# Expert weights fetched by one index gather per slot, or by two: gate with up, and down

## The chip, the cores and the metric

The kernel runs on one Trainium2 chip, on all 8 of its cores, as one program. Each core takes half of one of four sequences (2048 tokens). The metric is the time of one execution on the device in microseconds, that of the slowest core. The profile shows one execution; its page is that of the core with the longest span. Engines: PE is TensorE (PEld its weight loads), DVE is VectorE, ACT is ScalarE, POOL is GpSimd, SP is SyncE.

## What is computed

A transformer-like block: a mixing layer (retention and a convolution branch), a layer norm, and a mixture of experts. The change lies in the mixture. The reference, cut to it:

```python
def _hier_moe(u, p):                       # u (4, 4096, 1024), 32 experts in 4 groups of 8, EXPERT_FF 512
    ...
    eid = grp_idx * EXPERTS_PER_GROUP + top_i          # two experts of the best group, per token
    combine = jnp.einsum('nk,nke->ne', top_w, jax.nn.one_hot(eid, N_EXPERTS, dtype=jnp.float32))
    for e in range(N_EXPERTS):
        h = jax.nn.silu(t @ p['w_exp_gate'][e]) * (t @ p['w_exp_up'][e])
        y = y + combine[:, e:e + 1] * (h @ p['w_exp_down'][e])
```

Behind it stand the residual and a second layer norm.

## The kernel before

The program is a row of stages, with a fence of all engines between them. In stages 2 and 3, beside other work, `conv_experts` on POOL's queue reads each expert's float32 weights and writes them as bfloat16 into one table in device memory, `we_s`: for each expert 128 rows, and in a row of 12288 elements (24 KB) the partition's gate part (0 to 4095), its up part (4096 to 8191) and its down part (8192 to 12287). Stage 3d computes the routing: it sorts the 4096 pairs of token and expert by expert, into tiles of 128 rows. A tile holds tokens of one expert only, so the last tile of an expert is mostly not full.

The last stage (stage 4, `p4_*`) does the experts. It goes through NS = 63 slots, a slot being a tile. `p4_tile` gives the tile of slot i: the tiles stand in four strips of 16, and slot i takes strip i % 4, place i // 4. Buffer i % 4 so belongs to a strip, whose neighbours are often of the same expert. Where they are, the index vector `widx` has been set out of bounds, the gather then moves nothing, and the weights of slot i - 4 in that buffer are used again. Slots behind the last filled tile fetch no weights either.

POOL issues for each slot, in program order (`p4_pool`): the gather of 128 token rows into `XG[i % 4]` (L1678); the gather of the expert's weights into `WE[i % 4]` (L1683), after a wait until down of slot i - 4 is done (`p_dn`); the scatter of the result of slot i - 4 (`p4_scatter`, L1663), after a wait for VectorE's result (`v_y`). All three go through POOL's DMA queue, and each adds 16 to a semaphore when it has landed, also when it moved no bytes.

TensorE does per slot (`p4_pe`): gate/up of slot i, 16 matmuls of 128x512 (L1736), after a wait for the gather of `WE` (`d_we`); the transposes of slot i + 1's tokens (L1724); down of slot i - 1, 8 matmuls (L1748); the transposes of slot i's hidden tile (L1763). ScalarE copies the transposed tokens and takes silu of the gate result; VectorE multiplies by up (`HB`), scales down's result into one of three buffers `Y` (waiting until the scatter of three slots ago has landed, `d_y`), and copies the transposed hidden tile (`HT`).

Behind the slots, from some 2760 us on, the results are read back, summed with their weights and normalised, 16 tiles of 128 tokens.

Of the kernel before, what the change touches and what calls it, by code (L numbers as in the profile page):

```python
# [9 lines left out]
BF16 = mybir.dt.bfloat16  # L10
# [3 lines left out]
D = 1024  # L14
# [10 lines left out]
NE = 32  # L25
FF = 512
# [26 lines left out]
SPT = 16  # L53
XROW = 8 * FF + 8 * FF + 4 * D
R_BADA = 0
# [42 lines left out]
def conv_experts(K, S, pool, ex):  # L98
    rows = K.we_d[ex * 128:(ex + 1) * 128, :]
    pool.dma_start(out=rows[:, 0:4096].rearrange("p (k c) -> p k c", k=8),  # L100
                   in_=K.w_eg[ex].rearrange("(k p) c -> p k c", p=128)).then_inc(S("d_conv"), 16)
    pool.dma_start(out=rows[:, 4096:8192].rearrange("p (k c) -> p k c", k=8),
                   in_=K.w_eu[ex].rearrange("(k p) c -> p k c", p=128)).then_inc(S("d_conv"), 16)
    pool.dma_start(out=rows[:, 8192:12288].rearrange("p (k c) -> p k c", k=4),
                   in_=K.w_ed[ex].rearrange("(k p) c -> p k c", p=128)).then_inc(S("d_conv"), 16)
# [1549 lines left out]
def p4_tile(i):  # L1655
    return (i % NSTR) * SPT + i // NSTR
# [11 lines left out]
def p4_pool(K, S, pool):  # L1668
    last = pool.to_reg(NE * 128 - 1)
    ylast = pool.to_reg(2 * T - 1)  # L1670
    pool.wait_ge(S("v_yi"), 4)
    pool.wait_ge(S("v_tok"), 2)
    pool.wait_ge(S("d_conv"), 48 * NE)
    for i in range(NS):
        tl = p4_tile(i)
        if i >= NSTR:
            pool.wait_ge(S("p_xt"), i - NSTR + 1)
        pool.indirect_dma_start(out=K.XG[i % NSTR][:], out_offset=None, in_=K.u2_d,  # L1678
                                in_offset=bass.IndirectOffsetOnAxis(ap=K.tidx[:, tl:tl + 1], axis=0)
                                ).then_inc(S("d_xg%d" % (i % NSTR)), 16)  # L1680
        if i >= NSTR:
            pool.wait_ge(S("p_dn"), 2 * (i - NSTR + 1))
        pool.indirect_dma_start(out=K.WE[i % NSTR][:], out_offset=None, in_=K.we_d,  # L1683
                                in_offset=bass.IndirectOffsetOnAxis(ap=K.widx[:, tl:tl + 1], axis=0),
                                bounds_check=last, oob_is_err=False
                                ).then_inc(S("d_we%d" % (i % NSTR)), 16)
        if i >= NSTR:
            p4_scatter(K, S, pool, i - NSTR, ylast)
    for i in range(NS - NSTR, NS):
        p4_scatter(K, S, pool, i, ylast)  # L1690
# [26 lines left out]
def p4_pe(K, S, pe):  # L1717
# [9 lines left out]
    def gate_up(i):  # L1727
        W = K.WE[i % NSTR]
        X = K.XT[i % 2]
        pe.wait_ge(S("d_we%d" % (i % NSTR)), 16 * (i // NSTR + 1))  # L1730
        pe.wait_ge(S("a_xt"), i + 1)
# [8 lines left out]
    def down(i):  # L1740
        W = K.WE[i % NSTR]
        pe.wait_ge(S("v_hT"), i + 1)
        for half in range(2):
            if i >= 1:
                pe.wait_ge(S("v_y"), 2 * (i - 1) + half + 1)
            for f in range(4):
                c0 = 8192 + f * 1024 + half * 512
                ins = pe.matmul(K.PS[2 + half][:], lhsT=K.HT[i % 2][:, f * 128:(f + 1) * 128], rhs=W[:, c0:c0 + 512],  # L1748
                                start=(f == 0), stop=(f == 3))
# [101 lines left out]
def build_program():  # L1851
# [41 lines left out]
    K.mod_d = nc.dram_tensor("mod_s", [1, 6 * D], F32).ap()  # L1893
    K.we_d = nc.dram_tensor("we_s", [NE * 128, XROW], BF16).ap()
    K.u2_d = nc.dram_tensor("u2_s", [T, D], BF16).ap()
# [4 lines left out]
    with es:  # L1900
# [250 lines left out]
        with contextlib.ExitStack() as p4:  # L2151
            K.WE = [sb("we%d" % i, [128, XROW], BF16, p4) for i in range(NSTR)]
            K.XG = [sb("xg%d" % i, [128, D], BF16, p4) for i in range(NSTR)]
# [159 lines left out]
```

## Time and profile before

| | us |
|---|---|
| median of 3 runs | 2921.9 |
| runs | 2917.79, 2921.90, 3019.23 |
| the profiled execution | 2919.4 |
| span of its slowest core (core 1) | 2918.3 |
| spans of its 8 cores | 2866.9 to 2918.3 |
| mean granted TensorE clock of the cores | 0.832 to 0.839 |
| TensorE busy, core 1 | 2011.8 (69%) |
| VectorE, ScalarE, GpSimd busy, core 1 | 1329.5, 981.5, 578.1 |

The page divides the span into 40 slices of 73 us; slices 31 to 37 are the expert stage. A line of the costliest groups reads: line, engine, operation, what is written from what, form and count, then busy time in us, mean ns of one, and the idle time just ahead of these instructions with what ended most of it. In the chain of waits a row is a piece of the chain that ended last, "issue" being time in which an engine waited for nothing that the profile shows. A row of windows has the stretch, its length, then for PE, PEld, DVE, ACT and POOL the busy time with the number of instructions, the granted TensorE clock (1.00 is 2.4 GHz, 0.50 is 1.2 GHz), the mean busy share of the core's 16 DMA engines, and the GB/s that they moved.

### The profile page before, as it was taken

The page shows a single profiled execution, that of the slowest core. Times are in us where ns is not written, and L with a number is a line of the kernel's source. Part 1 is how long each engine was busy: PE and PEld are TensorE (multiplying, and loading weights), DVE is VectorE, ACT ScalarE, POOL GpSimd, SP SyncE. Part 2 cuts the span into 40 slices and gives each one's busy share as a digit, 9 for nine tenths or more (in the row PEclk, how much of TensorE's full clock was granted, in tenths as well). Part 3 has the DMA queues.
Part 4 walks back from the last instruction along what each step waited for, and adds up shares of the span by engine and source line. Part 5 has one row for each costly group of instructions (what it writes and reads, how often), then busy time and mean ns, then how long its engine had stood idle before and what let it go on. Part 6 is the DMA issues. An engine that isn't in the chain of part 4 may idle for free.

```text
span 2918.3 us, 35425 instructions; the slowest of 8 cores (2866.9 to 2918.3 us)
## 1 busy us (share of the span) xinstructions
PE 2011.8 (69%) x9559; PEld 919.6 (32%) x9559; DVE 1329.5 (46%) x2446; ACT 981.5 (34%) x1870; POOL 578.1 (20%) x939
## 2 busy tenths in 40 slices
PE   4879387777878873598646898947733788777600
PEld 2434133333333331244212343424421344333200
DVE  4954255555555554234625321246673233222376
ACT  2951334433433342223985311113310122111122
POOL 0000123333333323210010020000001334333200
PEclk8989798999888886699868998967756899898855
DMA  8548977878789679849929699342206888988755
GB/s 167 158 93 139 160 86 88 109 100 105 90 107 118 77 96 116 102 52 109 118 53 132 108 126 127 65 125 101 98 33 209 254 267 236 273 272 230 275 209 187
DMA packets 252525, 406.33 MB, mean 139 GB/s; under 512 B 77359, under 2 KB 196811, under 8 KB 246060
## 3 DMA queue, kind: packets, MB, share of 16 engines
q0 software_dynamic: 208496, 297.61, 60.2%
q1 hardware_dynamic: 43838, 106.44, 12.5%
q8 instruction: 87, 1.43, 0.2%
q14 instruction: 104, 0.85, 0.1%
HBM read 587.48 MB, written 169.37 MB: 259 GB/s over the span
## 4 chain that ended last, share of the span: by engine, by line
PE 41%; DMA 18%; DVE 12%; issue 11%; ACT 11%; POOL 3%; POOLq 2%; DVEq 1%; ACTq 0%; SPq 0%
DMA sb_we<-we_s,sb_widx 10%; PE pp_ps L745 6%; PE pp_ps L1736 4%; PE pp_ps L1042 4%; PE pp_ps L757 3%; ACT sb_z L1107 3%; PE pp_ps L1352 3%; PE pp_ps L1256 3%; PE pp_ps L1262 2%; PE pp_ps L1367 2%; POOLq L91 2%; PE pp_ps L1748 2%; DMA sb_rb<-retT_s 2%; PE pp_ps L469 2%; ACT sb_tt L1402 2%
## 5 line engine op out<-in xcount | busy, mean ns | idle before, releaser
L1736 PE MATMUL pp_ps<-sb_we,sb_xt 128*128 128x512 bf16 x1008 | 270.6, 430 | 110.2 <-DMA sb_we<-we_s,sb_widx 109.9
L745 PE MATMUL pp_ps<-sb_wvg,sb_u_own 128*128 128x512 bf16 x1024 | 298.3, 444 | 41.2 <-DMA sb_wq<-w_in 41.1
L1817 DVE TENSOR_TENSOR sb_hb<-sb_sgm,pp_ps 128x512 bf16<-128x512 f32 x63 | 43.3, 687 | 339.7 <-PE pp_ps L1736 309.2
L1736 PEld LDWEIGHTS pp_ps<-sb_we,sb_xt 128*128 128x128 bf16 x1008 | 105.1, 108 | 252.2 <-issue 173.1
L745 PEld LDWEIGHTS pp_ps<-sb_wvg,sb_u_own 128*128 128x128 bf16 x1024 | 108.3, 110 | 178.8 <-issue 102.6
L1781 ACT ACTIVATE sb_sgm<-pp_ps 128x512 f32<-128x512 f32 x63 | 37.6, 597 | 299.8 <-PE pp_ps L1736 294.6
L1107 ACT ACTIVATE sb_z<-pp_ps,sb_cwp 32x512 bf16<-32x512 f32 x96 | 133.4, 1389 | 13.2 <-PE pp_ps L1067 10.8
L1042 PE MATMUL pp_ps<-sb_wvg,sb_u_own 128*128 128x512 bf16 x512 | 124.5, 387 | 11.4 <-DMA sb_bz<-b_in 11.4
L829 ACT ACTIVATE sb_r<-sb_ot,sb_rs 128x256 bf16<-128x256 f32 x128 | 64.9, 507 | 198.7 <-POOL sb_rs L642 198.6
L640 POOL TENSOR_SCALAR sb_rv<-sb_mv 128x1 f32<-128x1 f32 x128 | 28.4, 222 | 496.8 <-DVE sb_mv L939 496.8
L1303 DVE TENSOR_TENSOR sb_ga<-pp_ps,sb_ga 128x512 f32<-128x512 f32 x32 | 22.1, 691 | 226.7 <-PE pp_ps L1265 218.0
L1683 POOL DMA_INDIRECT sb_we<-we_s,sb_widx x63 | 63.1, 1001 | 297.7 <-PE pp_ps L1748 296.6
L1774 ACT ACTIVATE sb_xt<-pp_pse 128x1024 bf16<-128x1024 bf16 x63 | 64.5, 1024 | 166.8 <-PE pp_pse L1724 165.2
L1748 PE MATMUL pp_ps<-sb_we,sb_hT 128*128 128x512 bf16 x504 | 119.0, 379 | 1.2 <-DVE sb_hT L1823 1.2
L1067 PE MATMUL pp_ps<-sb_Z,sb_dg 128*128 128x512 bf16 x288 | 85.5, 458 | 41.1 <-ACT sb_z L1107 33.3
L1808 DVE TENSOR_TENSOR sb_y<-pp_ps,sb_gtf 128x512 f32<-128x512 f32 x126 | 87.0, 691 | 52.5 <-PE pp_ps L1748 50.3
L712 PE MATMUL pp_psb<-sb_cstb,sb_r 128*128 128x128 bf16 x256 | 37.7, 233 | 105.0 <-ACT sb_r L829 104.8
L1284 ACT ACTIVATE sb_ga<-pp_ps,sb_fm 128x512 f32<-128x512 f32 x32 | 22.0, 687 | 229.7 <-PE pp_ps L1256 229.6
L951 DVE CAST sb_vv<-pp_ps 128x256 bf16<-128x256 f32 x128 | 53.8, 420 | 96.2 <-PE pp_ps L746 95.2
L816 ACT ACTIVATE sb_L<-sb_Sl 128x256 bf16<-128x256 f32 x120 | 49.9, 416 | 133.6 <-DVE sb_Sl L903 133.6
L1367 PE MATMUL pp_ps<-sb_wr,sb_tt 128*128 128x36 f32 x256 | 57.0, 404 | 52.7 <-ACT sb_tt L1402 52.7
L924 DVE SCALAR_TENSOR_TENSOR sb_T_<-pp_ps,sb_fm,sb_coso 128x512 f32<-128x512 f32 x64 | 48.0, 751 | 91.0 <-ACT sb_qb L853 91.0
(353 smaller groups left out, 4277.2 us busy)
## 6 DMA issues: line engine op xcount, KB each, us to landing
we_s<-w_exp_gate POOLq DMA_DIRECT2D x32, 1024.0 KB, 24.1
we_s<-w_exp_up POOLq DMA_DIRECT2D x32, 1024.0 KB, 32.3
we_s<-w_exp_down POOLq DMA_DIRECT2D x32, 1024.0 KB, 39.4
sb_rb<-retT_s SPq DMA_DIRECT2D x8, 2048.0 KB, 33.2
sb_yg<-y_s SPq DMA_DIRECT2D x32, 512.0 KB, 6.5
sb_wvg<-w_in POOLq DMA_DIRECT2D x24, 512.0 KB, 19.2
sb_xt<-xa SPq DMA_DIRECT2D x18, 512.0 KB, 4.8
sb_xt<-xo SPq DMA_DIRECT2D x16, 512.0 KB, 4.1
```

The costliest lines, as they stand in the source:

```text
L745: pe.matmul(pv[:], lhsT=K.u_own[:, k, c * 128:(c + 1) * 128], rhs=W["wvg"][:, k, :], start=(k == 0), stop=False)
L757: ins = pe.matmul(K.PSQ[:], lhsT=wt[:, k, :], rhs=K.u_own[:, k, blk * 512:(blk + 1) * 512], start=(k == 0), stop=(k == 7))
L829: act.activation(K.R16[b % 2][:], K.OT[b % 2][:], AF.Copy, scale=K.RS[b % 2][:, 0:1]).then_inc(S("a_r16"), 1)
L1042: pe.matmul(pz[:], lhsT=K.u_own[:, k, nb * 512:(nb + 1) * 512].rearrange("p (n f) -> p n f", f=4)[:, :, p], rhs=wz[:, k, :], start=(k == 0 ...
L1067: ins = pe.matmul(pc[:], lhsT=K.DG[:, g % DGR, x * 128:(x + 1) * 128], rhs=K.Z[:, g, x:x + ZN], start=(x == 0), stop=(x == 8))
L1107: act.activation(p3a_out(K, g, q), K.PS[g % 6][32 * q:32 * q + 32, :], AF.Identity, bias=K.cwp[32 * q:32 * q + 32, 36 * NG + g:36 * NG + g ...
L1256: ins = pe.matmul(K.PS[4 + q][:], lhsT=W["wg"][:, k, q * 128:(q + 1) * 128], rhs=K.u_own[:, k, bs], start=(k == 0), stop=(k == 7))
L1352: pe.matmul(K.PS[half][:], lhsT=K.comb[:, k, ts_], rhs=K.wmo[:, k, hs], start=(k == 0), stop=False)
L1367: ins = pe.matmul(K.PS[4 + tile % 2][:, 0:36], lhsT=K.T32[tile % 2][:, dt, :], rhs=K.wr32[:, dt, :], start=(dt == 0), stop=(dt == 7))
L1736: ins = pe.matmul(K.PS[j][:], lhsT=X[:, k * 128:(k + 1) * 128], rhs=W[:, j * 4096 + k * 512:j * 4096 + (k + 1) * 512], start=(k == 0), sto ...
L1748: ins = pe.matmul(K.PS[2 + half][:], lhsT=K.HT[i % 2][:, f * 128:(f + 1) * 128], rhs=W[:, c0:c0 + 512], start=(f == 0), stop=(f == 3))
L1808: v.tensor_tensor(K.Y[i % 3][:, half * 512:(half + 1) * 512], K.PS[2 + half][:], K.gtf[:, half * 512:(half + 1) * 512], ALU.mult).then_inc ...
```

## The change

The table `we_s` becomes two: `wgu_s` with gate and up (8192 elements in a row, 16 KB) and `wdn_s` with down (4096 elements, 8 KB). The four buffers `WE` become four of `WGU` and four of `WDN`, of the same size together. A slot's weights are fetched by two gathers with the same indices. That of gate and up waits until gate/up of slot i - 4 is done (`p_gu`) and not for its down; that of down waits for down of slot i - 4, as the whole did before, and stands in POOL's order one slot later, behind the gate/up gather of slot i + 1. The scatter stays behind the down gather, and so moves a slot later too. On TensorE gate/up waits for `d_wgu`, and down has a wait of its own for `d_wdn`.

```diff
--- before.py
+++ after.py
...
 def conv_experts(K, S, pool, ex):
-    rows = K.we_d[ex * 128:(ex + 1) * 128, :]
+    rows = K.wgu_d[ex * 128:(ex + 1) * 128, :]
...
-    pool.dma_start(out=rows[:, 8192:12288].rearrange("p (k c) -> p k c", k=4),
+    pool.dma_start(out=K.wdn_d[ex * 128:(ex + 1) * 128, :].rearrange("p (k c) -> p k c", k=4),
...
-    for i in range(NS):
-        tl = p4_tile(i)
-        if i >= NSTR:
-            pool.wait_ge(S("p_xt"), i - NSTR + 1)
-        pool.indirect_dma_start(out=K.XG[i % NSTR][:], out_offset=None, in_=K.u2_d,
-                                in_offset=bass.IndirectOffsetOnAxis(ap=K.tidx[:, tl:tl + 1], axis=0)
-                                ).then_inc(S("d_xg%d" % (i % NSTR)), 16)
-        if i >= NSTR:
-            pool.wait_ge(S("p_dn"), 2 * (i - NSTR + 1))
-        pool.indirect_dma_start(out=K.WE[i % NSTR][:], out_offset=None, in_=K.we_d,
-                                in_offset=bass.IndirectOffsetOnAxis(ap=K.widx[:, tl:tl + 1], axis=0),
-                                bounds_check=last, oob_is_err=False
-                                ).then_inc(S("d_we%d" % (i % NSTR)), 16)
-        if i >= NSTR:
-            p4_scatter(K, S, pool, i - NSTR, ylast)
+    for i in range(NS + 1):
+        if i < NS:
+            tl = p4_tile(i)
+            if i >= NSTR:
+                pool.wait_ge(S("p_xt"), i - NSTR + 1)
+            pool.indirect_dma_start(out=K.XG[i % NSTR][:], out_offset=None, in_=K.u2_d,
+                                    in_offset=bass.IndirectOffsetOnAxis(ap=K.tidx[:, tl:tl + 1], axis=0)
+                                    ).then_inc(S("d_xg%d" % (i % NSTR)), 16)
+            if i >= NSTR:
+                pool.wait_ge(S("p_gu"), 2 * (i - NSTR + 1))
+            pool.indirect_dma_start(out=K.WGU[i % NSTR][:], out_offset=None, in_=K.wgu_d,
+                                    in_offset=bass.IndirectOffsetOnAxis(ap=K.widx[:, tl:tl + 1], axis=0),
+                                    bounds_check=last, oob_is_err=False
+                                    ).then_inc(S("d_wgu%d" % (i % NSTR)), 16)
+        if i >= 1:
+            n = i - 1
+            tl = p4_tile(n)
+            if n >= NSTR:
+                pool.wait_ge(S("p_dn"), 2 * (n - NSTR + 1))
+            pool.indirect_dma_start(out=K.WDN[n % NSTR][:], out_offset=None, in_=K.wdn_d,
+                                    in_offset=bass.IndirectOffsetOnAxis(ap=K.widx[:, tl:tl + 1], axis=0),
+                                    bounds_check=last, oob_is_err=False
+                                    ).then_inc(S("d_wdn%d" % (n % NSTR)), 16)
+            if n >= NSTR:
+                p4_scatter(K, S, pool, n - NSTR, ylast)
...
     def gate_up(i):
-        W = K.WE[i % NSTR]
+        W = K.WGU[i % NSTR]
         X = K.XT[i % 2]
-        pe.wait_ge(S("d_we%d" % (i % NSTR)), 16 * (i // NSTR + 1))
+        pe.wait_ge(S("d_wgu%d" % (i % NSTR)), 16 * (i // NSTR + 1))
...
     def down(i):
-        W = K.WE[i % NSTR]
+        W = K.WDN[i % NSTR]
+        pe.wait_ge(S("d_wdn%d" % (i % NSTR)), 16 * (i // NSTR + 1))
         pe.wait_ge(S("v_hT"), i + 1)
...
-    K.we_d = nc.dram_tensor("we_s", [NE * 128, XROW], BF16).ap()
+    K.wgu_d = nc.dram_tensor("wgu_s", [NE * 128, 8 * D], BF16).ap()
+    K.wdn_d = nc.dram_tensor("wdn_s", [NE * 128, 4 * D], BF16).ap()
...
-            K.WE = [sb("we%d" % i, [128, XROW], BF16, p4) for i in range(NSTR)]
+            K.WGU = [sb("wgu%d" % i, [128, 8 * D], BF16, p4) for i in range(NSTR)]
+            K.WDN = [sb("wdn%d" % i, [128, 4 * D], BF16, p4) for i in range(NSTR)]
```

POOL's DMA issues in the expert stage, with buffer numbers, two slots from its middle (`xg` are tokens, `we`, `wgu` and `wdn` weights, `y_s` the results). Before:

```order
L1678 DMA sb_xg0<-u2_s,sb_tidx 128x1024
L1683 DMA sb_we0<-we_s,sb_widx 128x12288
L1663 DMA y_s<-sb_y1,sb_yidx 4096x1024
L1678 DMA sb_xg1<-u2_s,sb_tidx 128x1024
L1683 DMA sb_we1<-we_s,sb_widx 128x12288
L1663 DMA y_s<-sb_y2,sb_yidx 4096x1024
```

And now:

```order
L1678 DMA sb_xg0<-u2_s,sb_tidx 128x1024
L1683 DMA sb_wgu0<-wgu_s,sb_widx 128x8192
L1692 DMA sb_wdn3<-wdn_s,sb_widx 128x4096
L1662 DMA y_s<-sb_y0,sb_yidx 4096x1024
L1678 DMA sb_xg1<-u2_s,sb_tidx 128x1024
L1683 DMA sb_wgu1<-wgu_s,sb_widx 128x8192
L1692 DMA sb_wdn0<-wdn_s,sb_widx 128x4096
L1662 DMA y_s<-sb_y1,sb_yidx 4096x1024
```

Between the gathers of tokens stand now two weight gathers, the second of them for the slot before (buffer 3 behind buffer 0), and the scatter follows that one.

TensorE in the same stage, a slot near its end, with the names of the semaphores waited for (the program uses semaphores again under other stages' names, so a name only tells one from another). Before:

```order
L1736 MATMUL pp_ps0<-sb_we0,sb_xt_0 128x512 [waits s_a_rT,s_a_xt,s_v_h]
L1736 MATMUL pp_ps0<-sb_we0,sb_xt_0 128x512 x7
L1736 MATMUL pp_ps1<-sb_we0,sb_xt_0 128x512 x8
L1724 MATMUL pp_pse0<-sb_cstb,sb_xg1 128x128 [waits s_d_retT,s_a_xt]
L1724 MATMUL pp_pse0<-sb_cstb,sb_xg1 128x128 x7
L1748 MATMUL pp_ps2<-sb_we3,sb_hT1 128x512 [waits s_v_hT,s_v_un]
L1748 MATMUL pp_ps2<-sb_we3,sb_hT1 128x512 x3
```

And now:

```order
L1745 MATMUL pp_ps0<-sb_wgu0,sb_xt_0 128x512 [waits s_a_rT,s_a_xt,s_v_h]
L1745 MATMUL pp_ps0<-sb_wgu0,sb_xt_0 128x512 x7
L1745 MATMUL pp_ps1<-sb_wgu0,sb_xt_0 128x512 x8
L1733 MATMUL pp_pse0<-sb_cstb,sb_xg1 128x128 [waits s_d_retT,s_a_xt]
L1733 MATMUL pp_pse0<-sb_cstb,sb_xg1 128x128 x7
L1758 MATMUL pp_ps2<-sb_wdn3,sb_hT1 128x512 [waits s_v_sm,s_v_hT,s_a_li]
L1758 MATMUL pp_ps2<-sb_wdn3,sb_hT1 128x512 x3
```

The order is the same. The first matmul of down (the sixth row) had waits for the hidden tile and for VectorE's results; it has a third one now, for its own weights.

## Rows read from the trace of the kernel before

**Rows 1.** The cores: span from first to last instruction, granted TensorE clock.

```profile
core 0: 2908.0 us, clock 0.834
core 1: 2918.3 us, clock 0.832
```

**Rows 2.** The page's costliest groups, slowest core (columns: see above).

```profile
L1736 PE MATMUL pp_ps<-sb_we,sb_xt 128*128 128x512 bf16 x1008 | 270.6, 430 | 110.2 <-DMA sb_we<-we_s,sb_widx 109.9
...
L1683 POOL DMA_INDIRECT sb_we<-we_s,sb_widx x63 | 63.1, 1001 | 297.7 <-PE pp_ps L1748 296.6
```

**Rows 3.** Windows, core 1, expert stage: length, busy per engine (count), clock, DMA share, GB/s.

```profile
2213.00:2750.00 537.00, 415.11 (x2253) 199.57 (x2254) 148.10 (x247) 103.42 (x127) 185.62 (x187) 0.88 0.88 264
```

**Rows 4.** The chain of waits, 2684 to 2700 us: start us, us, what.

```profile
2684.45 6.00 PE pp_ps L1736 x16
...
2692.62 0.22 PE pp_pse L1763 x4
2692.85 3.45 PE pp_ps L1736 x16
2696.30 0.45 PE pp_pse L1724 x8
2696.75 1.74 PE pp_ps L1748 x8
...
2699.24 14.27 DMA sb_we<-we_s,sb_widx
```

**Rows 5.** The instructions in order of time, POOL: start us, us, engine, line, operation.

```profile
2700.51 1.02 POOL L1663 DMA_INDIRECT y_s<-sb_y,sb_yidx  x1 [0.27 <-issue]
```

**Rows 6.** Windows, core 1: the seven stretches with a low DMA share.

```profile
2290.00:2310.00 20.00, 17.44 (x92) 8.30 (x93) 4.80 (x8) 3.84 (x5) 6.90 (x8) 0.83 0.63 190
2350.00:2360.00 10.00, 10.00 (x62) 5.12 (x61) 3.67 (x6) 2.65 (x3) 2.99 (x3) 0.93 0.46 130
2380.00:2390.00 10.00, 10.00 (x43) 4.32 (x44) 2.40 (x4) 1.62 (x2) 0.95 (x2) 0.72 0.63 117
2410.00:2430.00 20.00, 19.54 (x124) 10.13 (x123) 7.47 (x13) 5.27 (x7) 10.54 (x11) 1.00 0.68 211
2500.00:2510.00 10.00, 9.91 (x44) 4.38 (x45) 2.31 (x4) 1.62 (x2) 0.95 (x1) 0.75 0.48 94
2610.00:2630.00 20.00, 16.07 (x84) 7.67 (x85) 4.81 (x8) 3.76 (x5) 6.57 (x7) 0.83 0.59 131
2680.00:2700.00 20.00, 15.55 (x79) 7.31 (x80) 4.95 (x9) 3.24 (x4) 6.46 (x7) 0.83 0.52 121
```

**Rows 7.** Windows, core 0: its four stretches with a low DMA share.

```profile
2290.00:2320.00 30.00, 27.72 (x172) 14.24 (x171) 10.94 (x19) 7.08 (x9) 14.47 (x15) 1.00 0.54 145
2330.00:2350.00 20.00, 17.68 (x88) 8.30 (x89) 4.80 (x8) 3.84 (x5) 7.00 (x8) 0.83 0.65 177
2390.00:2410.00 20.00, 18.61 (x103) 9.11 (x104) 5.62 (x10) 4.86 (x6) 8.16 (x9) 0.91 0.50 117
2680.00:2690.00 10.00, 10.00 (x57) 4.97 (x56) 2.67 (x5) 2.22 (x3) 2.74 (x3) 0.88 0.52 130
```

**Rows 8.** Windows, core 1: stretches at full DMA share.

```profile
2511.00:2550.00 39.00, 28.31 (x145) 13.13 (x144) 9.61 (x16) 6.41 (x8) 13.28 (x14) 0.87 0.99 303
2636.00:2683.00 47.00, 31.88 (x169) 14.98 (x166) 12.01 (x20) 7.51 (x9) 15.96 (x17) 0.85 0.99 279
2702.00:2740.00 38.00, 30.97 (x174) 15.07 (x173) 12.00 (x20) 7.55 (x10) 12.74 (x13) 0.92 0.99 334
2219.00:2290.00 71.00, 39.26 (x180) 17.46 (x180) 10.78 (x18) 10.41 (x12) 13.99 (x15) 0.74 0.99 311
2730.00:2740.00 10.00, 8.00 (x40) 3.60 (x39) 2.40 (x4) 1.67 (x3) 0.99 (x1) 0.85 1.02 435
```

**Rows 9.** The chain of waits, at the stage's end: the last scatter.

```profile
2755.97 3.29 DMA y_s<-sb_y,sb_yidx
```

More of the change, by code:

```diff
@@ L53 @@
 SPT = 16
-XROW = 8 * FF + 8 * FF + 4 * D
 R_BADA = 0
@@ L1746, in down @@
             for f in range(4):
-                c0 = 8192 + f * 1024 + half * 512
+                c0 = f * 1024 + half * 512
                 ins = pe.matmul(K.PS[2 + half][:], lhsT=K.HT[i % 2][:, f * 128:(f + 1) * 128], rhs=W[:, c0:c0 + 512],
```

## The prediction

> **What bounds the kernel now.** I read the cores first: core 1 is the slowest and core 0 is 10.3 us behind it [rows 1], so what core 0 gains counts as well. Then the page's list of costliest groups: its first entry is the gate/up matmul of the expert stage (L1736), and the idle time ahead of it, 110.2 us, is a wait for the gathered weights `sb_we` [rows 2]. The change touches that stage alone in its order, so the rest is read as fixed: the stage runs from about 2213 to 2750 us on core 1, 537 us of 2918.3.
>
> In those 537 us the DMA engines are busy for a share of 0.88 and TensorE for 415 us [rows 3]. So a slot (one tile of 128 tokens with its expert) costs 537 / 63 = 8.5 us, while a slot that waits for no weights takes 3.45 (gate/up) + 0.45 (transposes) + 1.74 (down) + 0.22 (transposes) = 5.86 us of TensorE [rows 4]. 63 x 5.86 is only 369 us. The stage is bound by bytes: 264 GB/s x 537 us is 141.8 MB, and over long stretches in which the engines never rest (share 0.99) the rate is 279 to 334 GB/s, some 306 weighted by length [rows 8]; at 306 the bytes would need 463 us. What lies between is the missing share: 0.12 x 537 = 64 us.
>
> Where is it missing? In places where no gather is outstanding. A gather of `WE` is issued when down of slot i-4 has ended; a slot whose expert is already in its buffer moves no bytes. Where two or three such slots follow each other, everything outstanding lands, and the next gather that does move bytes is issued only when TensorE has worked down to it. The chain of waits shows one case: TensorE starts on a gather's weights at 2684.45, runs through two slots, and at 2698.5 a down ends and lets the next one go, which is 14.27 us on its way [rows 4]. Meanwhile the share from 2680 to 2700 is 0.52 [rows 6].
>
> **What the change does to this, part by part.**
>
> *Earlier release.* Gate/up of slot i now waits on POOL for gate/up of slot i-4 alone. In the case above that ended at 2684.45 + 6.00 = 2690.45, and down of the same slot at 2696.75 + 1.74 = 2698.49: 8.0 us later, since one whole slot lies between them in TensorE's order (second order extract). So two thirds of a load (gate and up, 8192 of 12288 columns) can start up to 8.0 us earlier wherever the queue was dry. The last third starts when it did before; it finds the queue busy with the first two.
>
> What this fills: core 1 has seven stretches with a share of 0.68 or less [rows 6]. Their missing parts are 7.4, 5.4, 3.7, 6.4, 5.2, 8.2 and 9.6 us (length x (1 - share)). No gap can shrink by over 8.0, so 44.1 us can be filled. On core 0 there are four [rows 7]: 13.8, 7.0, 10.0 and 4.8; cut at 8.0 they give 27.8. Shallower dips I leave out.
>
> *What a filled microsecond is worth.* Not a whole one. The same queue at full share moved 279 GB/s in one stretch and 334 in another, and 435 for 10 us near the stage's end [rows 8]: a busy DMA engine is not one at its peak, and how fast it goes depends on what else is drawing. All cores fill their gaps at once. Bounds: 0 (the memory gives what it gives, every filled gap is paid back by slower transfers) and 1. I choose 2/3, nearer to 1, as the mean rate at full share (306) is well under the 435 that was reached. Core 1: 44.1 x 2/3 = 29.4 us; core 0: 18.5 us. The Trainium skill, HBM Reference, section Specifications, gives two cores that share a memory about 716 GB/s; the stage's 264 per core is 528 per pair if all read alike, so by that page the factor would be nearer 1. No run here has shown it, and the sum doesn't use it.
>
> *The first load.* Gate and up of slot 0 land when two thirds of the bytes have come, so TensorE starts some 4 us earlier. The queue is full from then on (share 0.99 to 2290 [rows 8]), so this changes no end: 0.
>
> *63 more gathers on POOL.* Each costs 1.00 us and 0.27 behind it [rows 5]. POOL then needs 4 x 1.28 = 5.1 us per slot against TensorE's 5.86, and it waits 296.6 us in the stage now [rows 2]. It fits, barely: after down(i-6) it must issue the down gather, the scatter and the next token gather (3.8 us) before gate/up(i-4) ends, 0.22 + 3.45 us later. Up to 0.2 us of each 8.0 is lost; 0 in the sum. Were POOL over 5.86, each excess would come 63 times.
>
> *The added completion of a load.* 34 loads of core 1's 63 slots move bytes (537 us x 264 GB/s less 63 token tiles and 4096 result rows, over 3.15 MB). The split makes 34 more transfers. Below: nothing, as in the stretch of 39 us at 0.99 [rows 8] POOL issued 14 gathers and scatters and the engines never rested. Above: a scatter of 0.5 MB alone in the queue took 3.29 us to land [rows 9], of which 1.7 us is its bytes at 306 GB/s, so 1.6 us x 34 = 54 us if nothing overlaps. I take 3 us, close to the lower end, since the stretch is this very queue under load.
>
> *Moved waits on TensorE.* Down(i) now has its own wait. Its weights stand in the queue right behind gate/up of slot i+1, which TensorE must do first; that takes 3.45 to 6.00 us [rows 4], and 1.05 MB take 3.4 us at 306 GB/s. Covered: 0; uncovered it is 3.4 us, and held up behind it are slot i's result on VectorE and the release of the down buffer. *Moved scatter:* the scatter of slot i-4 goes out one gate/up gather later than now. VectorE's result of slot i-1 waits for its buffer, so where TensorE has caught up with the queue, down(i) comes up to about 3.3 us after the weights it needs. The queue has the next gather by then, so its cover is the transfer of that gather, over 7 us; 0. *The rest:* the bytes, the matmuls and the converting copies ahead of the stage stay the same: 0. Only the row pitch of the tables changes.
>
> **Sum.** Core 1: 2918.3 - 29.4 + 3 = 2891.9. Core 0: 2908.0 - 18.5 + 3 = 2892.5, now level with it. The profiled execution took 2919.4, 1.1 over its span, and the median of the runs shown is 2.5 above that: 2892.5 + 3.6 = 2896. That is 0.9% less.
>
> **The rivals.** *A, the gap isn't what costs (no change).* All cores draw from shared memory; what one fills, the others lose, factor 0: 2908.0 + 3 on core 0, 2921 on core 1, so about 2925. For it: rates at full share that differ by a fifth between stretches. Against it: 435 GB/s in one window. *B, full worth.* Factor 1: core 0 2908.0 - 27.8 + 3 + 3.6 = 2887; this is also where the page above leads. Were the cap of 8.0 too low where gaps are two (the 30 us stretch of core 0), some 6 less; with the shallow dips filled too, 3 more. *C, the fixed cost of a transfer (slower).* If each of the 34 added transfers leaves the queue empty for its landing, 1.6 us x 34 = 54 us: 2896 - 3 + 54 = 2947; with factor 0 on top core 1 makes 2918.3 + 54 + 3.6 = 2976. It decides from 18.5 / 34 = 0.5 us per added transfer on core 0. Against it stands the share of 0.99. The Trainium skill, DMA: Bandwidth & Descriptors, section Anatomy of one DMA, states a fixed cost of about 2.0 us for each such DMA beside its bytes; unhidden, that is 68 us by an estimate from that page, and 2961 in place of 2896. The trace has its transfers overlapped, and so speaks against taking it 34 times. *D, the moved waits bite.* If down's weights or the late scatter hold TensorE at every load by 3.4 us and the queue runs dry behind it, as much is lost as won: 2915 to 2925; for it, POOL's order puts them later; against it, the cover above.
>
> **How the numbers follow.** Forecast 0.52 (2890 to 2906), B 0.14, A and D together 0.24, C 0.10. Predicted 2896. The range takes in the forecast, B, A and D: 2873 to 2928. The bound of 2%, about what a measurement of this kernel can tell from no change, is 58 us: under 2863 needs the whole missing share of 64 us back on core 1, and as much on the others, 0.03; over 2980 needs C with factor 0 and transfers that also get slower, 0.05; between them 0.92.
>
> **What would show it.** After: the stage's DMA share at 0.93 or more and its length some 18 to 30 us less on each core; the stretches of rows 6 gone or half as deep; the wait of gate/up for its weights under 110 us; at full share a rate not under 280 GB/s (if it falls, A). A new wait of down for `wdn` under 20 us in all (if over 60, D). POOL idle ahead of the gate/up gather still positive in most slots. Wrong would be: the same length with a share near 1 (A), a share that stays at 0.88 with more dips (C or D), or a change ahead of 2213, where I expect none.

## The result and the profile after

The changed kernel takes 2917.1 us (median of 20 runs) against 2931.5 us for the kernel before (20 runs on the same chips); the ratio is 0.9955, 95% interval 0.9933 to 0.9976. That is 13 us less, where 26 were forecast. A few executions of either kernel are some per cent longer, with a lower granted clock on the cores of one die; they are in the medians, but all ratios here leave them out.

The cores that answer to [rows 1]:

```profile
core 0: 2910.4 us, clock 0.837
core 1: 2913.3 us, clock 0.838
```

Core 1 is 5 us shorter and core 0 is 2 us longer, where 26.4 and 15.5 us less were forecast.

The windows of the whole expert stage, core 1 and core 0 (they answer to [rows 3]; length, PE, PEld, DVE, ACT, POOL, clock, DMA share, GB/s), each with a long stretch inside it (to [rows 8]):

```profile
2223.00:2749.00 526.00, 410.51 (x2268) 198.17 (x2268) 147.31 (x252) 102.99 (x127) 250.52 (x251) 0.92 0.97 271
2270.00:2600.00 330.00, 269.37 (x1512) 131.07 (x1512) 96.57 (x165) 67.87 (x84) 166.52 (x168) 0.94 1.00 273
```

```profile
2207.00:2749.00 542.00, 415.78 (x2268) 198.76 (x2268) 146.57 (x252) 103.14 (x127) 250.53 (x251) 0.90 0.95 269
2260.00:2600.00 340.00, 261.46 (x1420) 124.30 (x1421) 90.39 (x158) 63.67 (x79) 157.15 (x158) 0.91 0.98 273
```

The gaps are filled: the share is 0.97 where it was 0.88. But for 330 us at a share of 1.00 core 1 moves 273 GB/s, where the full stretches of before gave 306 in the mean. Cut into 40 slices, the stage's DMA share on core 1 (tenths, 9 is 90% or more) before and after:

```profile
DMA  9999994979597887989996999999984999939992
```

```profile
DMA  9999999999999999999999999999986999999994
```

The gaps have gone and most of the time has stayed. Over the 8 cores the stage, from the first token gather's issue to the last scatter's, took 537.0 us in the mean before (share 0.853, 263 GB/s) and 527.6 us after (0.944, 268 GB/s). Within one execution the cores' stages differ by up to 28 us (519 to 547 before), so below I use means over cores, and the timed ratio beside them. Each kernel was profiled once, so how far such a mean varies from one execution to another isn't known.

The chain of waits on core 1 shows the transfers of a full queue (it answers to [rows 4]):

```profile
2558.07 21.82 DMA y_s<-sb_y,sb_yidx
...
2584.62 30.73 DMA sb_wgu<-wgu_s,sb_widx
...
2615.69 5.04 PE pp_ps L1745 x16
...
2622.35 7.71 another core or an unknown queue
...
2657.15 26.20 DMA sb_xg<-u_s,sb_tidx
```

A load's two thirds are 30.73 us on their way where the whole load took 14.27 [rows 4]: it stands behind others now, and the chain runs through scatters and token gathers too.

The costliest groups of the page after, which answer to [rows 2]:

```profile
L1745 PE MATMUL pp_ps<-sb_wgu,sb_xt 128*128 128x512 bf16 x1008 | 253.4, 409 | 62.6 <-DMA sb_wgu<-wgu_s,sb_widx 57.7
L1818 DVE TENSOR_TENSOR sb_y<-pp_ps,sb_gtf 128x512 f32<-128x512 f32 x126 | 83.4, 688 | 184.6 <-DMA y_s<-sb_y,sb_yidx 125.1
...
L1758 PE MATMUL pp_ps<-sb_wdn,sb_hT 128*128 128x512 bf16 x504 | 124.7, 392 | 2.6 <-DVE sb_hT L1833 2.6
```

And the waits of core 1 in the stage, by total (engine, what it was about to do, what it waited for: us, times, longest):

```profile
DVE sb_y L1818 <- DMA y_s<-sb_y,sb_yidx: 125.1, 24, 12.1
...
POOL y_s L1662 <- DVE sb_y L1818: 84.8, 20, 10.1
...
PE pp_ps L1745 <- DMA sb_wgu<-wgu_s,sb_widx: 57.7, 20, 6.2
POOL sb_wdn L1692 <- PE pp_ps L1758: 56.9, 33, 5.3
...
POOL sb_wgu L1683 <- PE pp_ps L1745: 38.8, 10, 7.7
...
PE pp_pse L1733 <- DMA sb_xg<-u_s,sb_tidx: 36.0, 14, 12.7
ACT sb_sgm L1791 <- remote: 28.8, 4, 7.8
```

Gate/up's wait for weights has halved (109.9 to 57.7 us; the next section shows that the earlier release isn't what did it), down waits for no weights at all, POOL is busy for 250.5 of 526 us. New are a wait of VectorE for the scatter of three slots ago, which takes long to land in a queue that is always full, a wait of TensorE for tokens, and waits for "remote", something that the profile can't name; none of these stood in the trace before by more than 14.5 us. So two suspects are in view: the transfers themselves got slower (A), or the new wait for a result buffer took the gain (a form of D).

### The profile page after: what moved, and what is told of

Read it like the earlier page. It is cut to its first block, busy times and chain, and to the rows that moved or that the text cites. A ratio compares the mean times of both kernels' runs of the same rounds, so it can differ in the third digit from the quotient of the medians.

```text
span 2913.3 us, 35610 instructions; the slowest of 8 cores (2874.0 to 2913.3 us)
## 1 busy us (share of the span) xinstructions
PE 1998.4 (69%) x9559; PEld 911.7 (31%) x9559; DVE 1325.1 (45%) x2446; ACT 979.7 (34%) x1870; POOL 641.8 (22%) x1002
## 4 chain that ended last, share of the span: by engine, by line
PE 40%; DMA 16%; DVE 12%; ACT 11%; issue 11%; POOL 4%; POOLq 2%; another core or an unknown queue 2%; DVEq 1%; ACTq 0%; SPq 0%
PE pp_ps L744 6%; DMA sb_xg<-u_s,sb_tidx 4%; PE pp_ps L1041 4%; PE pp_ps L756 3%; PE pp_ps L1255 3%; ACT sb_z L1106 3%; DMA y_s<-sb_y,sb_yidx 3%; PE pp_ps L1261 3%; DMA sb_wgu<-wgu_s,sb_widx 3%; PE pp_ps L1351 3%; PE pp_ps L1745 3%; POOLq L90 2%; PE pp_ps L1366 2%; PE pp_ps L468 2%
## 5 line engine op out<-in xcount | busy, mean ns | idle before, releaser
L1745 PE MATMUL pp_ps<-sb_wgu,sb_xt 128*128 128x512 bf16 x1008 | 253.4, 409 | 62.6 <-DMA sb_wgu<-wgu_s,sb_widx 57.7
L1745 PEld LDWEIGHTS pp_ps<-sb_wgu,sb_xt 128*128 128x128 bf16 x1008 | 101.3, 104 | 190.7 <-issue 100.9
L1758 PE MATMUL pp_ps<-sb_wdn,sb_hT 128*128 128x512 bf16 x504 | 124.7, 392 | 2.6 <-DVE sb_hT L1833 2.6
L1066 PE MATMUL pp_ps<-sb_Z,sb_dg 128*128 128x512 bf16 x288 | 85.4, 458 | 41.1 <-ACT sb_z L1106 33.3
L1662 POOL DMA_INDIRECT y_s<-sb_y,sb_yidx x63 | 64.8, 1029 | 113.5 <-DVE sb_y L1818 87.2
```

What stands on the lines that cost most here:

```text
L1066: ins = pe.matmul(pc[:], lhsT=K.DG[:, g % DGR, x * 128:(x + 1) * 128], rhs=K.Z[:, g, x:x + ZN], start=(x == 0), stop=(x == 8))
L1745: ins = pe.matmul(K.PS[j][:], lhsT=X[:, k * 128:(k + 1) * 128], rhs=W[:, j * 4096 + k * 512:j * 4096 + (k + 1) * 512], start=(k == 0), sto ...
```

## The experiments

### The split alone

Two tables, two gathers, but both issued together after the wait for down of slot i - 4, and the scatter where it was:

```diff
-                pool.wait_ge(S("p_gu"), 2 * (i - NSTR + 1))
+            pool.wait_ge(S("p_dn"), 2 * (i - NSTR + 1))
...
-        if i >= 1:
-            n = i - 1
...
+        pool.indirect_dma_start(out=K.WDN[i % NSTR][:], out_offset=None, in_=K.wdn_d,
```

> The changed kernel's two tables, two buffers and two gathers, but both gathers of slot i are issued together and wait for down of slot i-4 as before, and the scatter of slot i-4 stands right behind them. So the split alone, without the earlier release and without the later scatter. Theory M (memory shared by the cores: the DMA engines' time in the stage is set by how fast memory answers, the split itself costs nothing): within 0.2% of before, DMA share of the stage again 0.84 to 0.88, 260 GB/s. Theory S (the split costs: a second completion per load, shorter rows or another row pitch, and it ate half of the gain): 8 to 15 us slower than before, with fewer GB/s at full share. Theory W (the moved scatter and down's own wait ate it): as M, within 0.2%, and VectorE's wait for y_s near 0.

Measured: ratio 0.998 (0.9943 to 1.0017), stage 536.6 us in the mean, as before (537.0). The added gathers and completions cost at most some 5 us (the upper end, 1.0017) and, by the middle of the interval, nothing. Rival C with its 54 us is out; 3 us, as in the sum, can't be told from 0. (The Trainium skill, DMA: Bandwidth & Descriptors, Anatomy of one DMA, states about 2.0 us of fixed cost per DMA; the time shows none of it here, where other transfers are under way.) The stage's mean (536.6 against 527.6 us) says that the gain came with the earlier release, or with the later places of the down gather and the scatter, which no run parts from it. The timed ratios (0.998 and 0.9955) overlap and don't show this by themselves.

Two things of the changed kernel are there already, without any earlier release. The first is TensorE's waits on core 1:

```profile
PE pp_ps L1739 <- DMA sb_wgu<-wgu_s,sb_widx: 64.4, 20, 5.0
PE pp_pse L1727 <- DMA sb_xg<-u_s,sb_tidx: 46.3, 26, 11.8
```

In the mean of the 8 cores the wait for gate/up's weights is 107 us before, 61 with the split alone and 68 after the change; the wait for tokens is 13, 40 and 36 us. So the wait for weights was halved by the split, which put part of it on the tokens and didn't make the stage shorter. The second is the DMA share: 0.853 before, 0.878 here, in a stage of the same length. The queue's own row on core 1 (packets, MB, share of 16 engines over 526 us):

```profile
q0 software_dynamic: 32112, 140.08, 88.3%
```

It has 32112 packets in place of some 23040 for the same bytes. Share times length, the time for which this queue keeps an engine busy, is 449 us before and 462 us here in the mean of the cores. About 13 us of what the changed kernel's share seems to fill are thus the split's own.

### Five result buffers

The changed kernel with `Y` five times instead of three, its waits and the final wait adapted:

```diff
-            if i >= 3:
-                v.wait_ge(S("d_y%d" % (i % 3)), 16 * (i // 3))
+            if i >= 5:
+                v.wait_ge(S("d_y%d" % (i % 5)), 16 * (i // 5))
```

> The changed kernel with five result buffers Y in place of three, so that VectorE need not wait until the scatter of three slots ago has landed. In the changed kernel that wait is 125 us in 24 pieces on core 1. Theory W: this wait holds TensorE's down and with it the release of buffers, so 8 to 15 us less than the changed kernel. Theory M and theory S: the queue is full anyway (share 0.97 on core 1), the wait only moves to the gathered weights; within 0.2% of the changed kernel (0.9955 of before), the wait for y_s gone, that for the weights back.

Measured: 0.9949 (0.9901 to 0.9997), stage 522.3 us in the mean. VectorE no longer waits for a scatter, and TensorE waits for weights and tokens about as long as with three buffers (57.7 and 36.0 us; core 1):

```profile
PE pp_ps L1745 <- DMA sb_wgu<-wgu_s,sb_widx: 68.1, 24, 6.3
PE pp_pse L1733 <- DMA sb_xg<-u_s,sb_tidx: 41.8, 19, 10.9
```

The wait of 125 us is gone, and 2 us of time with it (0.9955 to 0.9949): nearly all of it lay beside the wait for bytes. The interval is 14 us wide to either side and the stage's mean is 5 us less, so a few us may have been there; the 8 to 15 us of theory W are not borne out, though the time alone doesn't exclude them. That leaves the transfers as what got slower.

### The neighbour's draw taken away

In both kernels the odd cores fetch expert weights only for the first slot of each strip (so they use the wrong experts' weights afterwards; the even cores do all their work):

```diff
+    v.tensor_scalar(r4[:, :, 1:SPT], r4[:, :, 1:SPT], K.cst[:, C_SEL:C_SEL + 1], None, ALU.max).then_inc(S("v_rep"), 1)
```

> The kernel before, but on the odd cores (the second half of each sequence) every slot after the first of its strip fetches no weights and uses those of the first again, so that their result is not the right one: 4 loads in place of 32 to 34. The even cores do all their work. Theory M: the even cores' rate at full DMA share rises from some 306 to over 350 GB/s, their stage gets 30 us or more shorter. Theory S and theory W: the even cores' stage stays within 5 us of 547.0 (core 0), 534.5 (core 2), 519.1 (core 4), 542.6 (core 6).

> The changed kernel with the same edit: weights for the first slot of each strip only, on the odd cores, whose result is then not the right one. Theory M: with the other cores out of the way, the earlier release is worth on the even cores nearly what the gaps hold, 20 us or more against the same edit of the kernel before, where with all cores drawing it was 4.8, 3.9, -4.3 and 13.4 us (cores 0, 2, 4, 6). Theory S and theory W: the gain is as small as with all cores, under 10 us on their mean.

The stage on core 4 (window rows as above): the kernel before as it is, then with the odd cores' weights left out, then the changed kernel with them left out. On cores 0 to 3 of the last the clock was 0.80 to 0.81 in this execution, so only 4 and 6 are read.

```profile
2187.00:2706.00 519.00, 402.60 (x2226) 197.99 (x2268) 151.41 (x252) 103.35 (x127) 187.35 (x189) 0.91 0.87 275
```

```profile
2208.00:2692.00 484.00, 396.60 (x2226) 196.94 (x2268) 151.30 (x252) 103.43 (x127) 187.65 (x188) 0.92 0.82 295
```

```profile
2185.00:2628.00 443.00, 384.46 (x2226) 192.43 (x2268) 148.84 (x252) 102.59 (x127) 250.10 (x251) 0.96 0.91 322
```

The even cores' stage falls from 535.8 to 482.0 us in the kernel before although their own transfers are the same, and the change is then worth 42 us (485.2 to 443.2 on cores 4 and 6). When the neighbour doesn't draw, a filled gap is paid nearly in full. That rests on one profile of each kernel and on two cores.

### Whose draw it is

The kernel before with both cores of every second pair (2, 3, 6, 7) fetching no weights beyond the first slots:

```diff
+        cst[:, C_IDL] = b % 2
...
+    v.tensor_scalar(r4[:, :, 1:SPT], r4[:, :, 1:SPT], K.cst[:, C_IDL:C_IDL + 1], None, ALU.max).then_inc(S("v_rep"), 1)
```

> The kernel before, but cores 2, 3, 6 and 7 (two of the four pairs) fetch weights only for the first slot of each strip, so that their result is not the right one; cores 0, 1, 4 and 5 do all their work. Theory M with memory shared by a pair: those four stay where they were, stages of 547.0, 543.8, 519.1 and 539.7 us within 8 us. Rival, memory or a path shared by more than a pair: their stages shorten by 20 us or more, as those of the even cores did (by 64.5, 59.6, 34.6 and 56.6 us) when the odd ones fetched nothing.

Measured: the cores that draw, 0, 1, 4 and 5, took 551.9, 535.4, 555.0 and 553.7 us, where they took 547.0, 543.8, 519.1 and 539.7 before. None got shorter by 20 us or more, as the rival had it; but only cores 0 and 1 stayed within 8 us or near it. Core 5 took 14 us more and core 4 took 36 more, and why stays open. With the odd cores' run above, this leaves cores 1 and 5 as the one that core 0 shares with: its partner is odd, and it is not among the quiet ones. I take it to be the neighbour, core 1; no run parts the two.

### Padding rows that fetch nothing

About half of the 128 rows of a mean tile are padding, and `tidx` holds 0 there: each of them reads token 0. Here (`rt_rep` is 1 in a padding row) their index lies out of bounds from the second slot of each strip on, so they move nothing. First in the kernel before, then in the changed one:

```diff
-    v.scalar_tensor_tensor(out=K.tidx[:], in0=K.PS[2][:, 64:128], scalar=128.0, in1=K.rt_eid[:], op0=ALU.mult,
-                           op1=ALU.add).then_inc(S("v_tok"), 1)
+    v.tensor_scalar_mul(po, K.rt_rep[:], 4096.0).then_inc(S("v_po"), 1)
...
-                                in_offset=bass.IndirectOffsetOnAxis(ap=K.tidx[:, tl:tl + 1], axis=0)
+                                in_offset=bass.IndirectOffsetOnAxis(ap=K.tidx[:, tl:tl + 1], axis=0),
+                                bounds_check=tlast, oob_is_err=False
```

> The kernel before with the same skipped rows. Theory M: the bytes are saved here as well, but the queue runs dry more often, so less than in the changed kernel: 20 to 28 us under before, 0.990 to 0.993. Rival: under 8 us.

> The changed kernel, and in the token gathers the rows behind a tile's last token are skipped (index out of bounds, from the second slot of each strip on), where before they fetched token 0 again: some 3900 of the 8064 rows of 2 KB, 8.0 MB of 142 MB that a core's queue moves in the stage. The result stays the reference's. Theory M (the stage is bound by what memory gives to all cores together): time follows bytes, 8.0 MB at 268 GB/s is 30 us less than the changed kernel, some 2885 us, 0.985 of before. Rival: the stage is bound by something that does not count bytes (completions, late reactions of the engines, the chain of slots): under 10 us less than the changed kernel.

Measured: 0.9836 (0.973 to 0.9942) and 0.9673 (0.9571 to 0.9775); the stage 510.7 and 459.2 us in the mean. The queue moved 7.6 MB less per core in the mean (8.0 were estimated), some 25 us at 300 GB/s, and the stage got 26 and 68 us shorter. Both ratios lie below what was expected (0.990 to 0.993, and 0.985), though the interval of the first reaches 0.994. Either the change is worth more once fewer bytes are wanted, or the padding rows cost something beside their bytes. All of them read one row of memory.

### The same rows, spread

The number and size of all transfers as in the original, but a padding row reads the token of its partition's number instead of token 0:

```diff
+    v.tensor_scalar(po, K.rt_rep[:], K.cst[:, C_P:C_P + 1], None, ALU.mult).then_inc(S("v_po"), 1)
+    v.wait_ge(S("v_po"), 1)
+    v.scalar_tensor_tensor(out=po, in0=K.PS[2][:, 64:128], scalar=128.0, in1=po, op0=ALU.mult,
+                           op1=ALU.add).then_inc(S("v_po"), 1)
+    v.wait_ge(S("v_po"), 2)
+    v.tensor_tensor(K.tidx[:], po, K.rt_eid[:], ALU.add).then_inc(S("v_tok"), 1)
```

> The same edit on the kernel before: padding rows fetch tokens 0 to 127 by their partition, same bytes and transfers. Theory H: the stage falls from 537 us (mean of the cores) toward the 511 us of the run without padding rows, but not to it, since the 8.0 MB are moved: 515 to 530 us, ratio 0.985 to 0.995. Theory N: no change, ratio 1.0. With both kernels free of the shared row, H says that the change is worth about 30 to 50 us (ratio of the two runs 0.98 to 0.99) where it was worth 13 us; N says 13 us again.

> The changed kernel, with one edit: the padding rows of a slot's token gather (about half of the 128 rows) no longer all fetch token 0, each fetches the token whose number is its partition (0 to 127). Number and size of all transfers stay as they are, the results too. Theory H (the padding rows are slow because they all read one row of memory, and hold the other queues up with it): the stage falls from the 528 us (mean of the cores) of the changed kernel nearly as far as without the padding rows (459 us), less what their 8.0 MB cost at about 290 GB/s (28 us), so to about 485 us, 0.975 to 0.982 of the kernel before, and the 4096-byte packets of the gathering queue take near 180 ns in the mean, as without the padding, instead of 290. Theory N (only their number and bytes count): stage 528 us, 0.9955 of the kernel before, packets at 290 ns.

Measured: 0.9892 (0.9842 to 0.9942) and 0.9796 (0.975 to 0.9842); stage 505.1 and 471.8 us. Theory N is out: nothing in the transfers but the address of the padding rows has changed, and both kernels are faster. It is theory H's direction, and both ratios lie in its ranges; the stages came out shorter than it said (515 to 530, and 485). In the second profile the granted clock on cores 6 and 7 was 0.79 in the stage; without these two cores the means are 506.2 and 468.4 us. The change is now worth 28 us (0.9796 against 0.9892) where it was worth 13. The two intervals touch at 0.9842, so 28 against 13 is not far outside the noise by time alone; the pair without padding rows (0.9836 and 0.9673, 48 us) says the same.

The queue's own row for the stage on core 1 (packets, MB, share of 16 engines), of the kernel before in 544 us and of the spread one in 515 us:

```profile
q0 software_dynamic: 23036, 140.05, 85.6%
```

```profile
q0 software_dynamic: 23040, 140.06, 78.1%
```

The same packets kept an engine busy for 0.856 x 544 = 466 us with the shared row and for 0.781 x 515 = 402 us without. For the changed kernel the row is

```profile
q0 software_dynamic: 32112, 140.08, 95.3%
```

```profile
q0 software_dynamic: 32112, 140.08, 88.7%
```

in 526 and 478 us: 501 against 424 us. The change by itself raised that time from 466 to 501 us for the same bytes; with the row spread it goes from 402 to 424. In the mean of the 8 cores it is 449 to 488 us with the shared row and 398 to 412 with the row spread, and the second rise, of 14 us, is no more than the split alone made. (The 290 and 180 ns per 4096-byte packet of the expectation can't be read from these rows; over all packets of the queue they give 250 and 211 ns.)

Why many reads of one row are slow, and whether they hold up the others or only take long themselves, no run shows.

### Both taken away

The changed kernel with the rows spread and the odd cores without weights. The 478 us in the expectation is a slip: the even cores of the spread kernel took 473.4 us in the mean.

> The changed kernel with padding rows spread over tokens 0 to 127, and with the odd cores fetching expert weights only in the first slot of each strip (their results are then wrong; the even cores' are not). It puts the two edits together that each made the stage shorter alone: the even cores took 443 us with the neighbour idle and the shared row, 478 us (mean of cores 0, 2, 4, 6 without 4: 483) with the row spread and the neighbour drawing. If both work on one resource, the memory that a pair of cores shares, then with the neighbour idle there is slack and the spreading adds little: even cores 425 to 445 us. If the shared row costs each core time of its own, whatever the neighbour does, the two add: 443 - (528 - 472) = about 390 us, down to the 401 to 410 us that an odd core needs without its weights. The odd cores, which fetch few weights but all token rows, took 401 to 410 us with the shared row; they stay there if TensorE bounds them.

The even cores took 410.4, 418.3, 482.8 and 436.7 us, so neither expectation was met on all of them. Core 0 and core 4:

```profile
2206.00:2616.00 410.00, 373.16 (x2226) 191.22 (x2268) 149.76 (x252) 103.42 (x127) 250.40 (x251) 0.97 0.92 356
```

```profile
2202.00:2685.00 483.00, 403.41 (x2268) 197.42 (x2268) 149.06 (x252) 102.54 (x127) 251.24 (x251) 0.91 0.82 296
```

On cores 0 and 2 the edits add in part: 414 us in the mean, against 443 us with the shared row (cores 4 and 6 of the changed kernel with the quiet neighbour). That is 29 of the 53 us that it would be if they added in full, so the row costs something with a quiet neighbour too, but less than with a busy one. Cores 4 and 6 did not get there. Core 5, an odd one, which moves 99 GB/s, took 488 us, where it took 402 in the kernel before with the same draw. Its waits:

```profile
ACT sb_sgm L1798 <- remote: 68.0, 8, 10.7
ACT sb_xt L1791 <- remote: 65.7, 18, 5.2
...
DVE sb_hb L1834 <- remote: 52.4, 10, 7.1
```

The trace names no releaser for these: an instruction starts up to 10.7 us (12.4 with the split alone) after what it needs was done by every record there is. Such waits stand mostly on the four cores of one die per execution (0 to 3 after the change: 48 to 152 us in the stage; 4 to 7 with the split alone: 127 to 245; here 110 to 280 on cores 4 to 7, 0 to 8 on the others; an exception is the changed kernel with the quiet neighbour, with 103 to 146 us on cores 4 to 7 and 19 and 25 on two of the other die), in every kernel with four transfers per slot on POOL's queue, and in none of the five traced here with three.

### A fourth transfer that moves nothing

The kernel before with one more gather per slot, all of whose indices are out of bounds:

```diff
+        pool.indirect_dma_start(out=K.DM[i % NSTR][:], out_offset=None, in_=K.u2_d,
+                                in_offset=bass.IndirectOffsetOnAxis(ap=K.oidx[:, tl:tl + 1], axis=0),
+                                bounds_check=ulast, oob_is_err=False
```

> The kernel before with one more gather per slot on POOL that moves nothing (all its indices out of bounds), into a buffer of its own, between the weight gather and the scatter. So 63 more issues and completions, without any other part of the change. In the traces of the split kernels the engines of one die react late at times (a transposed hidden tile is copied 1 us and more after its matmuls, 20 times on core 1 of the changed kernel), in those of the kernels with one gather never. Theory: it is the number of transfers on the queue that does this: such late copies appear here too, time within 0.3% of before. Rival: it belongs to the two weight gathers or to chance: none here. If an empty gather costs queue time, the price of 63 shows: over 5 us.

Measured: 1.0001 (0.9955 to 1.0048). The nameless waits come up here too, 51 to 102 us on cores 4 to 7, so it is the fourth transfer and not the split tables that goes with them. The time shows no cost, to within 14 us; the stage of this one profile is 548.5 us in the mean, 11.5 more than before (550 and 547 us on the two dies, 543 and 531 before). So "over 5 us" is neither shown nor excluded. What the nameless waits wait for stays open.

### The best version

The changed kernel without padding rows, and with five result buffers:

> The changed kernel whose padding rows fetch nothing, and with five result buffers instead of three. Without the padding rows the transfer queues are no longer full all the time (DMA share 0.83 to 0.94 in the run without the buffers), so VectorE's wait for an earlier scatter may now count: if it does, the stage falls below 459 us (mean of the cores) by up to 10 us, 0.962 to 0.966 of the kernel before. If the wait lies beside the waits for weights, as it did with the padding rows, the ratio is that of the run without the buffers, 0.967.

Measured: 0.9745 (0.9673 to 0.9817), 2854.3 us against 2926.0, and neither 0.962 to 0.966 nor 0.967. The intervals of this version and of the one with three buffers (0.9673, 0.9571 to 0.9775) overlap, so the buffers show no gain; either beats the kernel before by some 70 us or more and the changed one by some 60 or more. Cores 0 to 3, with 113 to 155 us of nameless waits, took 475 us for the stage; cores 4 to 7, with none, 436. With three buffers it was the other die: cores 4 to 7 with 124 to 228 us of them took 471 us, cores 0 to 3 with hardly any 447. That the waits are the cause isn't shown: before the change, with no such waits, the dies differed by 12 us too.

## Why the prediction was half right

The kernel was predicted at 2896 us, 0.9% less; it is 0.45% less. The measured 2917.1 us lies in the stated range only because that took in A and D.

**The bound** was read as bytes. It is the transfers, rightly, but not their bytes alone: the even cores' stage fell by 54 us when only the neighbour's draw went, and the mean of all cores of the kernel before by 32 us when only the address of the padding rows changed.

**The gaps and their filling** were right. Forecast were 44.1 us filled on core 1 and 27.8 on core 0. The missing share went from 0.13 x 544 to 0.03 x 526 on core 1, 55 us filled, and from 0.12 x 547 to 0.05 x 542 on core 0, 39 us. The surplus of 11 us on each need not be the shallow dips that I left out: the split alone brings both cores to a share of 0.90, which counts as 18 and 11 us filled, without an earlier release. Of the signs, a share "at 0.93 or more" came true (0.944 in the mean of cores), and so did "the wait of gate/up for its weights under 110 us", though by the split alone. A stage "some 18 to 30 us less on each core" came true on three of the 8 (18, 18 and 22 us); the others range from 13 us less to 4 us more.

**The factor 2/3 failed.** It is the step "What a filled microsecond is worth". Mean of the 8 cores:

| kernels compared | filled us | stage shorter by | factor |
|---|---|---|---|
| before and changed | 79.2 - 29.7 = 49.5 | 9.5 | 0.19 |
| both with the padding rows spread | 97.2 - 50.1 = 47.1 | 33.3 | 0.71 |
| both with the neighbour quiet (cores 4, 6) | 89.8 - 44.3 = 45.5 | 42.0 | 0.92 |

Filled is the stage's length times (1 - share), before less after; each row is one profile of each kernel. (Without cores 6 and 7, with their low clock, the second row's factor is 0.77.) Some 13 us of the filled time are the split's own; counted from the split alone, the first row is 36 us filled and 9 us shorter, a factor of 0.25, far from 2/3 still.

I had taken the factor from rates that differed between stretches and chosen the upper side, because one window showed 435 GB/s. What the runs put in its place: two things make a busy DMA engine slow, the draw of the pair's other core and the reads of one shared row, and filling the gaps is paid back where both are there. The time for which the queue keeps an engine busy rises by 39 us with both (449 to 488), by 14 with the row spread (398 to 412) and by 8 with the neighbour quiet (383 to 391, cores 4 and 6).

The rule I had written down for this caught it: "at full share a rate not under 280 GB/s (if it falls, A)". It is 273 on both cores over more than 300 us. So A, with its factor 0, was nearer than 2/3, though not in full. Once the row is spread the change is worth 28 us (0.9892 to 0.9796), about the 26 forecast; that the number is then met is luck in part, as the shared row stood in no term of the sum. Which tiles had padding was not looked at ahead of the change, and no run shows whether that is why the rate differed between stretches.

**The rate of a pair.** Before, two cores drew 527 GB/s together; with the rows spread, the changed kernel's cores 4 and 5 drew 322 + 313 = 635, the most that any pair here reached in its stage. The Trainium skill, HBM Reference, Specifications, gives 716 GB/s; by that page the factor had seemed nearer 1. With the shared row the trace does not agree (0.19), and no pair reached the page's rate.

**The costs of the split** were right as far as they can be told: together they lie between 17 us less and 5 us more (0.9943 to 1.0017), which holds the 3 us of the sum and 0. **Moved waits**: down never waited for `wdn`, forecast under 20 us. **POOL** kept up (busy for 250.5 of 526 us), but the sign "POOL idle ahead of the gate/up gather still positive in most slots" failed: that gather waited for its release only 10 times on core 1, as POOL often stood at the wait for down (33 times) or for VectorE's result (20 times). Five buffers took most of the latter away (4 times) and brought no gain that shows.

**Ahead of the stage** nothing was expected; stage starts differ by up to 11 us from one execution to another (core 1: 2212 and 2223) and in the mean of the cores by 3 us (2199 and 2202). Whether the change has a part in that isn't shown.

## What to carry to other kernels

A DMA share below 1 in a stage that is bound by bytes is no reserve by itself: compare the rate at full share in several stretches and ask, before counting a filled microsecond, what makes a busy engine slow. A sign that comes true may come from another part of the change: here the wait for weights was halved by the split alone, and the time stayed. Rows of an indirect gather that don't matter should be dropped by bounds or spread over many addresses, never pointed at one. And the longest wait of a profile after a change may lie wholly beside another; take it away before blaming it.

## What the runs showed of the hardware

- Rows of an indirect gather that all read one 2 KB row of memory are expensive: with about half of 8064 rows per core on one address, the queue's packets kept the engines busy for 466 us, and for 402 us with the same bytes on 128 addresses (core 1). The kernel before gained 1.1% and the changed one 1.6% (0.9955 to 0.9796) from that one index.
- Memory rate is shared by two cores: with the odd cores quiet, the same transfers ran at 295 instead of 265 GB/s (even cores of the kernel before), and in the changed kernel with the rows spread as well at 356 (core 0). Two quiet pairs did not make the others faster (549 us in the mean of the four, 537 before).
- The same bytes in more packets raise the share of time for which the DMA engines are busy without a cost in time that shows: 0.853 to 0.878 with the split alone, 32112 packets in place of 23040, stage 537.0 and 536.6 us.
- With a fourth transfer per slot on POOL's queue, even an empty one, engines of mostly one die start up to 12.4 us late with no releaser on record. Of the two kernels without padding rows, the die with these waits took 24 and 39 us longer for the stage than the other (471 against 447 us, 475 against 436); that they are the cause isn't shown. Whether it is there in executions without the profiler wasn't seen.
